# Squares of x moved from GpSimd to ScalarE, an early function-table load, and one more megabyte of weight ring, in a decoder layer on eight cores

## The diff under test

- The ring has 22 slots of 512 KB (eleven loads of 1 MB). The room comes from the buffer `vd` (8 KB in each partition), which is given up; what lay in it moves into `logit`, `bias` and `second`.
- The gathers have 11 slots: `place` (4), `second` (2), `third` (1), three slots of `raw` whose last load is of `p1`, and the first third of `second`. They wait for the end of `p1`, where they waited for the end of `y3`.
- x is squared by ScalarE in two activations of 128x2048 with accumulation, at units 1 and 2 of `q0`; its root follows at unit 3, and VectorE's reciprocal there. GpSimd's seven instructions on x and VectorE's reduction are gone.
- `K0_LATE` goes from 4 to 9: `k0` is evacuated at its side step 8, and the root of the own tokens' mean is taken at step 9.
- Some small VectorE preparations (`start`) move from the units of `k0` to those of `q0`; `hg` stays at unit 7 of `k0`.
- ScalarE begins with a Copy of one column, so that its function table is loaded before x arrives.
- The result leaves through `y` in place of `raw`.

```diff
-RAW = 20
+RAW = 22
-SLOTS = 9
+SLOTS = 11
-K0_LATE = 4
+K0_LATE = 9
...
+        x_squares = squares.rearrange("p (k c) -> p k c", c=P)
-        vd = sb("vd", [P, 2, 1024])
-        slots = [a[:, n * D:(n + 1) * D] for a, many in ((place, 4), (second, 3), (third, 1)) for n in range(many)]
-        slots.append(vd[:].rearrange("p m c -> p (m c)"))
+        spare = [t % (RAW // WIDE) for t in range(len(STREAM) - RAW // WIDE, len(STREAM) - 8)]
+        slots = [a[:, n * D:(n + 1) * D] for a, which in ((place, range(4)), (second, (1, 2)), (third, (0,))) for n in which]
+        slots += [raw[:, WIDE * n:WIDE * (n + 1)].rearrange("p s c -> p (s c)") for n in spare]
+        slots.append(second[:, 0:D])
...
-            for j in range(4):
-                part = slice(1024 * min(j, 1), 1024 * min(j, 1) + 1024)
-                x_ = natural[:, 1024 * j:1024 * (j + 1)]
-                pool.wait_ge(x_in[j + 1], 16)
-                if j == 0:
-                    pool.wait_ge(x_in[0], 16)
-                g.run(pool.tensor_tensor(squares[:, part], x_, x_, ALU.mult))
-                if j:
-                    pool.tensor_tensor(squares[:, 0:1024], squares[:, 0:1024], squares[:, 1024:2048], ALU.add).then_inc(x_sums, 1)
-                    pool.wait_ge(x_sums, j)
...
-            pool.wait_ge(used, AT["y3", UNITS - 1] + 1)
+            pool.wait_ge(used, AT["p1", UNITS - 1] + 1)
...
+                if name == "q0" and r in (1, 2):
+                    for j in range(5):
+                        act.wait_ge(x_in[j], 16)
+                    st.run(act.activation(x_squares, rows_of[:, :, r - 1], ACT.Square, accum_out=ssx[:, r - 1:r]))
+                if name == "q0" and r == 3:
+                    act.wait_ge(consts, 1)
+                    root(rsx[:], ssx, 1.0 / D).then_inc(x_root, 1)
...
+            act.wait_ge(gain_in, 16)
+            st.run(act.activation(tmp[:, 88:89], smalls[:, 0:1], ACT.Copy))
...
+                if name == "q0" and r == 3:
+                    dve.wait_ge(x_root, 1)
+                    inverse(rsx[:]).then_inc(x_norm, 1)
```

More of the change, by code:

```diff
@@ L175, in hybrid_layer @@
         keysT = natural[:, D:2 * D].rearrange("p (a k) -> p a k", k=NK)
-        vd = sb("vd", [P, 2, 1024])
-        slots = [a[:, n * D:(n + 1) * D] for a, many in ((place, 4), (second, 3), (third, 1)) for n in range(many)]
-        slots.append(vd[:].rearrange("p m c -> p (m c)"))
-        copies = vd[:].rearrange("p m c -> p (m c)").rearrange("p (k c) -> p k c", c=P)
+        spare = [t % (RAW // WIDE) for t in range(len(STREAM) - RAW // WIDE, len(STREAM) - 8)]
+        slots = [a[:, n * D:(n + 1) * D] for a, which in ((place, range(4)), (second, (1, 2)), (third, (0,))) for n in which]
+        slots += [raw[:, WIDE * n:WIDE * (n + 1)].rearrange("p s c -> p (s c)") for n in spare]
+        slots.append(second[:, 0:D])
+        copies = second[:, 0:D].rearrange("p (k c) -> p k c", c=P)
         y = sb("y", [P, 2, NB])
@@ L190, in hybrid_layer @@
         relb = sb("relb", [BUCKETS + 1, DIFF_H])
-        hot, toep = vd[0:BUCKETS + 1, 0, 0:2 * SPAN], vd[0:DIFF_H, 1, 0:2 * SPAN]
+        flat = logit[:].rearrange("p a b -> p (a b)")
+        hot, toep = flat[0:BUCKETS + 1, 0:2 * SPAN], flat[0:DIFF_H, 2 * SPAN:4 * SPAN]
         ident, ones_d, ones_v, ones_c, ones_h = (sb(n, [P, P]) for n in ("ident", "ones_d", "ones_v", "ones_c", "ones_h"))
@@ L203, in hybrid_layer @@
         att = rq[:, 4 * OWN:].rearrange("p (c t) -> p c t", t=OWN)
-        cross = vd[:, 0]
+        cross = bias[:].rearrange("p a b c -> p (a b c)")
         qc, qc2, cq = (cross[:, n * P:(n + 1) * P].rearrange("p (c t) -> p c t", t=OWN) for n in range(3))
         cp, pT = cross[0:OWN, 3 * P:5 * P], cross[:, 5 * P:6 * P].rearrange("p (m t) -> p m t", t=2 * OWN)
-        ctx_g = [a.rearrange("p (k t) -> p k t", t=2 * OWN) for a in (vd[:, 1], second[:, 2048:3072])]
+        ctx_g = [a.rearrange("p (k t) -> p k t", t=2 * OWN) for a in (flat, second[:, 2048:3072])]
         cst = sb("cst", [OWN, 4])
@@ L225, in hybrid_layer @@
         picked = sb("picked", [P, 4, OWN])
-        res = raw[:, 0, 0:NB]
+        res = y[:, 0]
         ps = [ctx.enter_context(nc.psum_tensor(f"ps{i}", [P, NB], F32)) for i in range(8)]
@@ L240, in hybrid_layer @@
         dve_step, act_step, pool_step = sem("dve_step"), sem("act_step"), sem("pool_step")
-        x_sums, own_sums, own_mean = sem("x_sums"), sem("own_sums"), sem("own_mean")
-        x_mean, x_norm = sem("x_mean"), sem("x_norm")
+        own_sums, own_mean = sem("own_sums"), sem("own_mean")
+        x_norm, own_root = sem("x_norm"), sem("own_root")
         mem_norm = sem("mem_norm")
@@ L399, in _ @@
             pool.wait_ge(evac, NUM["k1"] + 1)
-            pool.wait_ge(x_mean, 1)
+            pool.wait_ge(x_root, 1)
             for m in range(2):
@@ L503, in side @@
                 if name == "k0":
[L504 to L507, removed]
+                    if r == K0_LATE:
                         act.wait_ge(own_mean, 1)
-                        root(rso[:, 0], ps[7][:, 32:32 + OWN]).then_inc(x_root, 1)
+                        root(rso[:, 0], ps[7][:, 32:32 + OWN]).then_inc(own_root, 1)
                     if r == K0_LATE - 1:
@@ L639, in stream @@
                     inverse(rsm[:]).then_inc(mem_norm, 1)
-                if name == "k0":
+                if name == "k0" and r == 7:
+                    dve.wait_ge(own_in, 16)
+                    TT(hg[:], h[:], spread(smalls[:, G_MIX:G_MIX + KC], OWN), ALU.mult).then_inc(own_gained, 1)
+                if name == "q0":
                     start(r)
+                if name == "q0" and r == 3:
+                    dve.wait_ge(x_root, 1)
+                    inverse(rsx[:]).then_inc(x_norm, 1)
             junk = logit[:].rearrange("p (b a) m -> p b (a m)", b=2)
@@ L661, in start @@
             def start(r):
-                if r == 3:
+                if r == 1:
                     dve.wait_ge(consts, 1)
@@ L668, in start @@
                     TT(four[:], sel[:, 0:OWN], sel[:, OWN:2 * OWN], ALU.add).then_inc(sels, 1)
-                if r == 4:
+                if r == 2:
                     dve.wait_ge(small_in, 16)
@@ L674, in start @@
                     st.run(TS(cgk, cgk, CROSS_D ** -0.5, None, ALU.mult))
-                if r == 6:
+                if r == 4:
                     ws = smalls[:, WS:WS + SGU_H * OWN].rearrange("p (h t) -> p h t", t=OWN)
@@ L681, in start @@
                                                  lam[:, c:c + 1]).then_inc(lam_sum, 1)
-                if r == 7:
-                    dve.wait_ge(own_in, 16)
-                    TT(hg[:], h[:], spread(smalls[:, G_MIX:G_MIX + KC], OWN), ALU.mult).then_inc(own_gained, 1)
             def residual(name, i, gain):
@@ L750, in side @@
                 if name == "k0":
[L751 to L758, removed]
+                    if r == K0_LATE + 1:
+                        dve.wait_ge(own_root, 1)
                         st.run(inverse(rso[:, 0]))
```

## What the kernel has to compute

```python
def rmsnorm(x, g):
    y = x * lax.rsqrt(jnp.mean(x * x, axis=-1, keepdims=True) + 1e-6)
    return y * g

hn = rmsnorm(h, norm_mix_g)                   # h = x, 256 x 2048
z = hn @ w_in                                 # 2048 x 5120: u, v (gelu), q, k, vd
out_sgu  = u * (tril(w_s) @ rmsnorm(v) + b_s) # 8 heads of 128
out_diff = rmsnorm((softmax(q1 k1 + bias) - lam * softmax(q2 k2 + bias)) @ vd)
h = h + concat(out_sgu, out_diff) @ w_out     # 2048 x 2048
q = rmsnorm(rmsnorm(h) @ w_cq); k, v = rmsnorm(mem) @ w_ckv   # 4 heads of 512, 256 memory rows
h = h + softmax(rmsnorm(k) q) v @ w_co
q = rmsnorm(h, norm_ffn_g) @ peer_wq          # 8 heads, 16 experts of 16384 picked for each
h = h + sum_k gate_k * gelu(x . U[idx_k]) * V[idx_k]          # rows of 2048
```

## Where the time went without the edit

| | us |
|---|---|
| time, median of 3 runs (667.39 to 680.06) | 667.9 |
| time of the profiled execution | 668.26 |
| its span on the slowest core, core 4 | 666.5 |
| spans of the eight cores | 659.4 to 666.5 |
| busy: TensorE, VectorE, ScalarE, GpSimd | 474.8, 260.9, 159.4, 123.3 |
| moved by DMA | 216.95 MB, 326 GB/s over the span |

### Its profile

How to read it: one execution, slowest core, us unless ns; L and a number is a source line. 1 busy time by engine, 2 the same in 40 slices (tenths; PEclk the granted TensorE clock), 3 DMA queues, 4 the chain that set the end, 5 groups by cost and what they waited for, 6 DMA issues and landing times.

```text
span 666.5 us, 6700 instructions; the slowest of 8 cores (659.4 to 666.5 us)
## 1 busy us (share of the span) xinstructions
PE 474.8 (71%) x2670; PEld 269.1 (40%) x2670; DVE 260.9 (39%) x435; ACT 159.4 (24%) x266; POOL 123.3 (18%) x127
## 2 busy tenths in 40 slices
PE   2899898898999999999998588783262423333333
PEld 2676586566866667654663132240140000000000
DVE  2673465423554435332210000132758443433333
ACT  2444354313753424224211000121011000000000
POOL 5812200100000011100000001005525522433210
PEclk9999978798999999999999666666566555555555
DMA  7999999969989999999999999999999999999995
GB/s 220 334 340 337 319 314 353 325 228 301 319 275 330 338 345 341 347 335 338 343 345 345 339 332 343 344 347 327 336 345 337 343 342 326 344 343 340 338 333 188
DMA packets 31055, 216.95 MB, mean 326 GB/s; under 512 B 3741, under 2 KB 3749, under 8 KB 5168
## 3 DMA queue, kind: packets, MB, share of 16 engines
q1 hardware_dynamic: 21168, 146.74, 65.0%
q0 software_dynamic: 9856, 69.79, 30.9%
HBM read 216.24 MB, written 0.27 MB: 325 GB/s over the span
## 4 chain that ended last, share of the span: by engine, by line
PE 45%; DMA 36%; DVE 8%; ACT 5%; issue 3%; POOL 2%; POOLq 0%; SPq 0%; ACTq 0%; DVEq 0%
DMA place<-in_peer_v,index 18%; PE ps L1000 8%; PE ps L984 8%; DMA raw<-in_w_co 7%; PE ps L986 7%; PE ps L985 7%; DMA raw<-in_peer_wq 4%; DMA third<-in_peer_u,index 4%; PE ps L1026 3%; PE ps L1081 2%; DMA third<-in_peer_v,index 2%; PE ps L1137 2%; DVE w_lo L625 2%; PE ps L1173 2%; ACT w_hi L450 1%
## 5 line engine op out<-in xcount | busy, mean ns | idle before, releaser
L625 DVE TENSOR_TENSOR w_lo<-raw,w_hi 128x1024 fp32r<-128x1024 f32 x64 | 82.5, 1297 | 63.9 <-ACT w_hi L450 63.0
L984 PE MATMUL ps<-w_hi,hn_hi 128*128 128x512 f32 x224 | 95.2, 425 | 12.3 <-DVE w_lo L625 12.2
L985 PE MATMUL ps<-w_lo,hn_hi 128*128 128x512 f32 x224 | 91.2, 407 | 0.0
L986 PE MATMUL ps<-w_hi,hn_lo 128*128 128x512 f32 x224 | 91.1, 407 | 0.0
L450 ACT ACTIVATE w_hi<-raw 128x1024 fp32r<-128x1024 f32 x64 | 67.0, 1057 | 56.9 <-PE ps L986 41.3
L1000 PE MATMUL ps<-raw,hg 128*32 128x512 f32 x384 | 67.8, 688 | 10.3 <-DMA raw<-in_peer_wq 10.3
L1173 PE MATMUL ps<-place,picked 128*32 128x512 f32 x120 | 28.5, 1026 | 48.2 <-DMA place<-in_peer_v,index 48.2
L1000 PE MATMUL ps<-raw,stat 128*32 128x512 f32 x256 | 49.9, 765 | 14.4 <-DMA raw<-in_w_co 13.6
L984 PEld LDWEIGHTS ps<-w_hi,hn_hi 128*128 128x128 f32 x224 | 43.8, 195 | 31.1 <-DVE w_lo L625 14.1
L417 POOL TENSOR_TENSOR sqo<-h 128x128 f32<-128x128 f32 x8 | 3.7, 457 | 264.3 <-DVE h L692 264.3
L603 ACT ACTIVATE act_u<-act_u 128x1 f32<-128x1 f32 x32 | 6.5, 203 | 184.8 <-DVE act_u L746 184.8
(11 more groups left out here) (216 smaller groups left out, 537.7 us busy)
## 6 DMA issues: line engine op xcount, KB each, us to landing
raw<-in_w_in SPq DMA_DIRECT2D x39, 1024.0 KB, 16.0
raw<-in_w_ckv SPq DMA_DIRECT2D x32, 1024.0 KB, 15.7
raw<-in_w_out SPq DMA_DIRECT2D x16, 1024.0 KB, 13.6
raw<-in_w_cq SPq DMA_DIRECT2D x16, 1024.0 KB, 15.5
raw<-in_w_co SPq DMA_DIRECT2D x16, 1024.0 KB, 29.1
raw<-in_peer_wq SPq DMA_DIRECT2D x16, 1024.0 KB, 27.9
natural<-in_mem POOLq DMA_DIRECT2D x2, 1024.0 KB, 7.7
natural<-in_x_rows SPq DMA_DIRECT2D x3, 512.0 KB, 13.4
```

The source lines that it names most:

```text
L625: TT(w_lo[:, at], raw[:, at], w_hi[:, NTH_UNIT[b, r] % NH].bitcast(F32), ALU.subtract).then_inc(lo_done, 1)
L984: pe.matmul(o, sh, wh, start=(k == 0), stop=False)
L985: pe.matmul(o, sh, wl, start=False, stop=False)
L986: ins = pe.matmul(o, sl, wh, start=False, stop=(k == KC - 1))
```

## Forecast, written ahead of the run

DMA's loads and gathers bound it from 200 us on, the TensorE, VectorE and ScalarE chain to the end of `c0` before. 668.3 - 3.1 (ring) + 0 + 0 = 665.2, or 664.8 us against the 667.9 median; range 657.5 to 670.

## On the chip

The kernel needs nearly the same time, 0.28% less.

| | before | after |
|---|---|---|
| time, median of 33 runs each | 667.89 us (665.61 to 680.79) | 665.79 us (663.75 to 698.04) |
| ratio | | 0.9972, 95% interval 0.9963 to 0.9981 |
| profiled execution: time, span (core 4) | 668.26, 666.5 | 665.77, 664.0 |
| median span of the eight cores in it | 663.0 | 661.45 |
| mean granted clock of core 4 in it | 0.783 | 0.786 |

The account below looks back on a forecast made before the run.

Parts of the forecast that it names:

- The anchor at load 16: ScalarE still waits for `v0`'s first load until 72, so the 4.8 us TensorE gains in `k0` become slack: 0 booked.
- Rival (B): The wait at 72 does not bind; TensorE's 4.8 us reach the end of `c0`: 660.0 us, chance 0.18.
- The ring: Eleven loads in place of ten: one load less to do after `c0`, -3.1 us, bounds 0 to 4.1.
- 0.31 of 10 us idle, so 3.1 us to be filled: Second way to the ring's gain: DMA's idle share at 190 to 200 us gives 3.1 us.
- a share near 1.0 in 190 to 200: Sign of the ring's gain in the changed profile: DMA share near 1.0 at 190 to 200 us.
- Rival (D): An eleventh weight load only delays the `mem` loads; `c0` starts up to 3.1 us later: 667.9 us, chance 0.05.
- The `start` steps move into `q0`, where VectorE is mostly idle: 0: VectorE's small preparations, moved from `k0` into `q0`, cost 0.
- none of these is touched: Behind ScalarE's wait at 72, the evacuations, GpSimd's squares of `k1`, VectorE's sums and `w_lo` stay as they were.
- the third unit of `v0` still starts near 83.5: Sign that the wait at 72 holds: TensorE starts this unit near 83.5 us, as before.
- What ScalarE takes over: Before unit 6 of `k1`: 10.6 us of ScalarE work within TensorE's 12.0, cost 0; without the slack up to 0.9 us.
- Gather slots: Eleven in place of nine: DMA is already at 1.00 from 200 to 650 us, so 0.
- The clock, rival (C): Longer TensorE waits bring more low clock, 669.6 us; the reverse gives 3.4 us, 661.4; either sign, chance 0.14.

Follow-up runs that it names:

- e12: The change with the ring of before (20 slots, 10 gather slots) and the VectorE preparations two units earlier: 0.0 ± 0.4 us against the kernel before, undisturbed cores.
- e9: Ring and slots alone, `k0` as before, plus `k1` evacuated ahead of ScalarE's wait: -0.8 ± 0.4 us against the kernel before, ratio 1.0005.
- e10: The change with preparations two units earlier and `k1` evacuated ahead of ScalarE's wait, third run: -5.4 ± 0.4 us against the kernel before, undisturbed cores.
- e1: The change with the ring of before (20 slots, 10 gather slots): +2.0 ± 0.5 us against the kernel before, undisturbed cores.
- e6: The change itself again, as measure of its group: -1.4 ± 0.4 us against the kernel before on undisturbed cores, ratio 1.0002.
- e5: The change with a ring of nine loads (18 slots, 9 gather slots): +3.7 ± 0.5 us against the kernel before, ratio 1.0066.
- e3: Ring and gather slots of the change, with squares of x on GpSimd and `start` in `k0` again: -2.4 ± 0.4 us against the kernel before.
- e7: The change with VectorE's mask product and lambda sums at unit 2 of `q0`, not 4, second run: -2.8 ± 0.5 us against the kernel before, ratio 0.9941.
- e2: The change with VectorE's mask product and lambda sums at unit 2 of `q0`, not 4: -2.4 ± 0.9 us against the kernel before, undisturbed cores.
- e11: The change with 9 gather slots in place of 11: -1.8 ± 0.2 us against the kernel before, ratio 0.9965.

## Afterwards

### Why the prediction was right, and where it was not

**The anchor at load 16: right.** ScalarE waits until 72.16, now for 9.65 us. TensorE's `k1` ends 4.3 us earlier (its next block of `q` starts at 68.63 in place of 72.94; forecast 4.8), and by e12 it is worth 0.0 ± 0.4 us at the end, with the reserve on the layout made there. Rival (B), as the whole 4.8 us, is out for this kernel. But it was slack only for as long as ScalarE evacuates `k1` behind the wait: with `k1` out first, the same gain in `k0` is worth 4.6 ± 0.5 us (e9 to e10). The prediction named this condition in (B), "`k1`'s evacuation slips ahead of it", and with 4.8 us also nearly its price.

**The ring: right, and about the right size.** Forecast 3.1, bounds 0 to 4.1. Measured: 3.3 (e1 to e6), 2.6 for each of two (e5 to e6), 2.4 alone (e3), 2.8 between e12 and e7, 2.3 between e12 and e2. e5 to e6 and e3 are within one chip, the others across two. Most of them lie a little under 3.1. One reason is in the profile: DMA's share rose more than its rate did (0.76 MB more by 200 us, where a whole place is 1.049). Reading "0.31 of 10 us idle, so 3.1 us to be filled" took a busy engine for a fast one; the bytes would have said that this second way of reaching 3.1 was weaker than it looked. The sign that went with it, a share near 1.0 in 190 to 200, was missed too: it is 0.85. (Read from the digits, the 6 is slice 9 and the 8 slice 12, and not both near slices 8 to 10; the sum doesn't use them.) Rival (D) is out with the ring's runs.

**The step that failed: "The `start` steps move into `q0`, where VectorE is mostly idle: 0".** VectorE is mostly idle there, and that is just why the position in time follows not from the unit's number but from the last wait ahead of it. The part at unit 4 of `q0` is queued behind `w_lo` of the first units of `v0`, and so behind load 16. It runs at 75.5, not near 60, and there it meets GpSimd's squares of `k1`: 0.65 us of work became 3.9 us, and the reductions and `w_lo` behind it came 1.4 us later (11.6 to 11.7 in place of 10.2 us after load 16 on all cores). e7 against e6, one chip, gives 1.4 ± 0.5 us back. The forecast's claim that "none of these is touched" of the instructions behind the wait falls with it, and so does "the third unit of `v0` still starts near 83.5": it starts at 85.08. With -3.1 + 1.4 = -1.7 the sum would have been within 0.2 us of the measured -1.9; with the ring at 2.6 it would be -1.2, so the two errors aren't known to better than half a microsecond each.

The Trainium skill, in "SBUF — State Buffer", section "SBUF: two separate sides", says that the engine that starts first has the shared ports for its whole instruction and the other waits. The trace agrees: GpSimd's first square ends at 75.40 + 1.97 = 77.37 and the mask's product at 77.65; its second at 79.40 and the lambda sum at 79.48. The prediction used this rule for GpSimd's squares of x that went away, and didn't ask which of VectorE's moved instructions would meet squares that stayed.

**What ScalarE takes over: a small miss, without a price.** It was to fit by 1.4 us (the 32 records in 3.64 us are the eight units of `q0` and `q1` together, four to a unit and not eight as the description has it, so this reading holds); TensorE stands 0.74 us for `w_lo` of unit 6 of `k1` (the row at 62.95). The squares, the table load and the evacuation took what they were given: 1.90, 1.28, 1.27 us. That lies within the shortfall of 0.9 that stood as the bound, and the slack before 72 took it, as forecast.

**Gather slots: right**, as far as e11 can tell: 9 or 11 makes no difference that shows.

**The clock, rival (C): its other sign came, in part.** TensorE waits 3.69 us before the turn of `q0` at 75.95 (before: not at all), as feared. A stretch at the lower level begins in this wait, at 75.4, but it is over before the third unit of `v0`, and the one that stood behind this unit on core 4 is gone. Two stretches of core 4, first in the kernel before, then in the one after:

```profile
75.40:82.20 6.80, 6.10 (x32) 3.40 (x26) 4.16 (x6) 2.10 (x5) 3.70 (x2) 1.00 1.00 318
84.30:91.00 6.70, 6.70 (x23) 5.64 (x23) 4.35 (x6) 1.77 (x2) 0.00 (x0) 0.50 1.00 312
...
75.40:82.20 6.80, 6.25 (x18) 4.09 (x19) 6.66 (x9) 0.68 (x3) 4.00 (x2) 0.50 1.00 324
85.00:92.50 7.50, 7.42 (x41) 6.30 (x42) 6.35 (x9) 4.72 (x6) 0.00 (x0) 1.00 1.01 312
```

On all eight cores of the changed kernel the low stretch begins at 73.3 to 76.3 and ends before the third unit starts. In the kernel before, five of eight are at the lower level at the start of this unit or within 2 us of it. This is the reverse that (C) named: "a low stretch that is over by 83.5 and isn't followed by one gives 3.4 us". From the third unit to the end of `c0` core 4 has 23.9 us of low clock before and 17.1 after, the eight cores 18.6 and 16.7 on average, and the median core needs 106.4 and 104.8 us for this stretch. That is one execution of each; over the undisturbed cores of all profiled executions it is 19.0 ± 1.2 us where `k0` and its order are as before (12 cores of two kernels), and 15.5 ± 0.5 with the new `k0` and `k1` behind the wait as before (41 cores of seven). So the clock hides the late `w_lo`: on core 4 `c0` ends 1.6 us earlier than before, though its work began 1.5 later, and the mean over the cores is 0.2 us earlier. Of the 2.0 us by which the mean span falls in this execution, 1.7 lie behind the end of `c0`, where the ring was to give 3.1. A reader who looked only at the end of `c0` would find no trace of the failed step.

**What stays open.** Why the sum of e12 is 0.0 although its TensorE reaches the end of `c0` earlier than that of the kernel before (186.8 to 188.4 on its undisturbed cores, against 186.1 to 192.3): the time that remains is longer by as much (476 to 478 us against 473 to 475). So "the end of `c0` plus a constant" is only an approximation, good within two to four microseconds. The traces show this much. The earlier end is again less low clock, 14.8 us in place of 18.6. It was hardly turned into bytes: these cores had moved 62.4 MB by 200 us on average, the kernel before 62.2. And from 200 to 650 us they moved 338.0 GB/s against 339.0, which is 1.3 us in these two executions. Over the 72 undisturbed cores of all fourteen profiled executions the span follows the bytes moved by 200 us (correlation -0.91) more closely than the end of `c0` (0.71). No run takes apart why bytes and `c0` part.

### What to carry to other kernels

An instruction in a strictly ordered queue runs when the last wait ahead of it is over: before booking a moved step at nothing, find this wait, and look at what the other engines do just after it. A gain that is slack against a wait isn't lost for ever; look at what the waiting engine could do first, since here one line (-2.4 us and more) was worth as much as a megabyte of buffer. And count the bytes that DMA has moved by a given time, not only its busy share.

### What the runs showed of the hardware that was not expected

- Short VectorE instructions pay the most beside GpSimd: 0.42 became 2.12 us and 0.23 became 1.80, since each waited for a whole GpSimd square of 2 us. Where the two alternate on long ones, both pay: `w_lo` 4.59 for 2.36 (two of them), the squares 4.72 for 3.74.
- How long TensorE is at its lower level differs between cores that run the same program in one execution: from the third unit of `v0` to the end of `c0` it is 13.7 to 23.9 us in the kernel before, and 10.2 to 20.5 us on the undisturbed cores of e1. The core with 23.9 us needs 107.9 us for this stretch and the one with 13.7 us 103.5. This scatter is larger than the effects that were looked for, so no single core's trace could have settled them.
- A busy share is not a rate: DMA at a share of 0.92 moved 284 GB/s and at 0.85 242 GB/s, where 0.99 gave 338.
